# Folding six sums of squares on VectorE before TensorE adds them

**Profile.** One profiled execution on the slowest core, in us unless ns is written; L12 is line 12 of the kernel. 1 busy time (PEld: TensorE's weight loads), 2 busy tenths in 40 slices (PEclk: granted clock), 3 DMA queues, 4 the chain that ended last, 5 costly groups with the idle time before them and its releaser, 6 DMA issues. The chain is left out here.

```text
span 1590.2 us, 22019 instructions; the slowest of 8 cores (1563.9 to 1590.2 us)
## 1 busy us (share of the span) xinstructions
PE 1480.8 (93%) x9289; PEld 1418.3 (89%) x9289; DVE 644.1 (41%) x968; ACT 392.6 (25%) x627; POOL 507.5 (32%) x251
## 2 busy tenths in 40 slices
PE   5999999899889999999999999999999868887997
PEld 5999998899779999999999999999987755557996
DVE  4199797604674232332314223132356353212112
ACT  6234423533441212011121211212124222201001
POOL 6247873341634134141432414234234110000000
PEclk9888899999999999999999999999999989999998
DMA  5111110030202012020111202112110056028970
GB/s 165 54 41 41 40 54 27 26 84 1 56 12 67 27 54 66 29 67 28 54 50 34 78 17 64 34 47 69 39 40 14 1 177 240 2 69 262 303 240 14
DMA packets 119903, 110.69 MB, mean 70 GB/s; under 512 B 6968, under 2 KB 110229, under 8 KB 119421
## 3 DMA queue, kind: packets, MB, share of 16 engines
q1 hardware_dynamic: 119373, 104.02, 21.4%
q0 software_dynamic: 432, 5.24, 1.0%
HBM read 107.26 MB, written 1.99 MB: 69 GB/s over the span
## 5 line engine op out<-in xcount | busy, mean ns | idle before, releaser
L310 POOL TENSOR_TENSOR w_lo<-w_raw,w_hi 128x1024 fp32r<-128x1024 f32 x82 | 200.7, 2448 | 540.0 <-ACT w_hi L305 540.0
L63 PE MATMUL gate_bank<-operand_hi,w_hi 128*128 128x344 f32 (+1 forms) x560 | 181.4, 324 | 14.0 <-PEq L325 4.6
L64 PE MATMUL gate_bank<-operand_lo,w_hi 128*128 128x344 f32 (+1 forms) x560 | 181.5, 324 | 0.0
L65 PE MATMUL gate_bank<-operand_hi,w_lo 128*128 128x344 f32 (+1 forms) x560 | 181.0, 323 | 0.0
L63 PE MATMUL up_bank<-operand_hi,w_hi 128*128 128x344 f32 (+1 forms) x536 | 171.6, 320 | 3.0 <-DVE operand_lo L237 3.0
L64 PE MATMUL up_bank<-operand_lo,w_hi 128*128 128x344 f32 (+1 forms) x536 | 171.3, 320 | 0.0
L65 PE MATMUL up_bank<-operand_hi,w_lo 128*128 128x344 f32 (+1 forms) x536 | 170.9, 319 | 0.0
L63 PE MATMUL proj<-operand_hi,w_hi 128*128 128x344 f32 (+1 forms) x480 | 163.8, 341 | 1.7 <-PEq L325 1.7
L64 PE MATMUL proj<-operand_lo,w_hi 128*128 128x344 f32 (+1 forms) x480 | 162.7, 339 | 0.0
L65 PE MATMUL proj<-operand_hi,w_lo 128*128 128x344 f32 (+1 forms) x480 | 162.5, 338 | 0.0
L1468 DVE TENSOR_TENSOR summed<-summed,down_bank 128x344 f32<-128x344 f32 (+1 forms) x224 | 114.4, 511 | 96.3 <-PE down_bank L65 96.3
(11 more groups left out here) (369 smaller groups left out, 3023.3 us busy)
## 6 DMA issues: line engine op xcount, KB each, us to landing
w_raw<-in_w_ffn_gate SPq DMA_DIRECT2D x22, 512.0 KB, 3.9
w_raw<-in_w_ffn_up SPq DMA_DIRECT2D x22, 512.0 KB, 3.9
w_raw<-in_w_ffn_down SPq DMA_DIRECT2D x22, 512.0 KB, 3.7
w_gate<-in_w_ffn_gate SPq DMA_DIRECT2D x11, 1024.0 KB, 6.0
w_up<-in_w_ffn_up SPq DMA_DIRECT2D x11, 1024.0 KB, 8.6
w_down<-in_w_ffn_down SPq DMA_DIRECT2D x11, 1024.0 KB, 11.4
w_raw<-in_w_in_conv SPq DMA_DIRECT2D x20, 512.0 KB, 3.9
token_rows<-in_x_prompt SPq DMA_DIRECT2D x8, 512.0 KB, 6.9
```

Of the source, the lines that this page charges most:

```text
L63: pe.matmul(out, w_hi(k), x_hi(k), start=(k == 0), stop=False)
L64: pe.matmul(out, w_hi(k), x_lo(k), start=False, stop=False)
L65: mm = pe.matmul(out, w_lo(k), x_hi(k), start=False, stop=(k == chunks - 1))
L310: pool.tensor_tensor(self.c.w_lo[s][:], self.c.raw[r][:], self.c.w_hi[s][:].bitcast(F32), ALU.subtract).then_inc(self.lo_set, 1)
```

**Timings so far.**

| what | value |
|---|---|
| time, median of 3 runs (lowest to highest) | 1584.98 us (1579.22 to 1589.45) |
| time of the profiled execution; its span | 1592.04 us; 1590.2 us |
| TensorE matmul busy | 1480.8 us (93%) |
| VectorE busy | 644.1 us (41%) |
| ScalarE busy; GpSimd busy | 392.6 us (25%); 507.5 us (32%) |
| 1192 to 1212 us: TensorE busy, granted clock | 20.00 us, 1.00 is full: 0.96 |
| 1212 to 1232 us: TensorE busy, granted clock | 16.95 us, 1.00 |
| 1232 to 1252 us: TensorE busy, granted clock | 16.56 us, 0.83 |

**Computes.**

```python
def rmsnorm(x, g):
    xf = x.astype(jnp.float32)
    y = xf * lax.rsqrt(jnp.mean(xf * xf, axis=-1, keepdims=True) + RMS_EPS)
    return (y * g.astype(jnp.float32)).astype(x.dtype)

def swiglu_ffn(h, wg, wu, wd):
    return (jax.nn.silu(h @ wg) * (h @ wu)) @ wd
...
    for layer in range(DEPTH):
        hp = rmsnorm(yp, mix_pre_gain[layer])
...
        yp = yp + rmsnorm(op, mix_post_gain[layer])
        fp = swiglu_ffn(rmsnorm(yp, ffn_pre_gain[layer]), w_ffn_gate[layer], w_ffn_up[layer], w_ffn_down[layer])
        yp = yp + rmsnorm(fp, ffn_post_gain[layer])
```

**Change tried.**

`key_norm`, the object that holds the six units, is made with `folds=2` in place of `folds=0`.

```diff
-        key_norm = Norm(nc, ctx, c, "key0", units, space, gate_bank[0], summed)
+        key_norm = Norm(nc, ctx, c, "key0", units, space, gate_bank[0], summed, folds=2)
```

**Effect.** New time over old: 1.0077, so slower.

The kernel became slower: 1599.76 us (median of 20 runs) against 1589.78 us for the kernel before on the same chips (20 runs). The ratio is 1.0077, with a 95% interval of 1.0051 to 1.0103, so the loss is about 12 us and lies between 8 and 16 us. The medians are taken over all runs, a few of them disturbed; the ratio is taken from the undisturbed ones.

What follows compares the result with a forecast made beforehand. TensorE was taken as busy 93% of the run, alternating with VectorE in this stage. Early gains, unit 3's late sum and later returns were summed to minus 2 us, taken as minus 1: 1584 us, 8 in 10 between 1578 and 1591.

Steps and rivals of the forecast that it cites:

- about 10 us of idle there: TensorE ahead of unit 3's sum: its fold queues behind VectorE's subtraction ending at 1234.4 us, the sum being wanted at 1226.58.
- a total of minus 2 us, taken as minus 1: Net of the stage's gains and waits, minus 2 us, cut to minus 1 for a slower clock after the new idle.
- TensorE's list gets 21.5 us shorter, 3.6 us for each sum: Each norm sum on TensorE falls from 4.79 to 1.2 us; six units take 21.5 us off its list.
- A fold costs VectorE 2.5 us: Two additions on VectorE, about 1.6 and 0.9 us when undisturbed, 2.5 us per unit.
- its case for the other side: Slower end, about 1591 us, if idle leaves TensorE at half clock and GpSimd stretches folds to 3 us; over 1% slower: 0.03.
- The first units bring 1.3 us: At key tile 0, units 0 and 1 mostly save into a VectorE wait; unit 0's earlier reciprocal brings about 1.3 us.
- The sum of the late unit ends 5 us later: Unit 3's sum on TensorE, waiting for its queued fold, ends near 1236.5 in place of 1231.4 us.
- The last two units give back 7 us less a wait of 3: Behind unit 3, short sums of units 4 and 5 return about 7 us, less about 3 us waiting for the last fold.
- The slower clock takes a part: TensorE's clock drops after the new idle and takes part of the minus 2 us, leaving minus 1.
- the record of 0.62 us: A TensorE matmul after 3.44 us of idle took 0.62 us, twice the usual 0.32; cited as evidence of the slower clock.

**Why the prediction was wrong.**

Times here are counted in the stage in which the six norm units run, from ScalarE's first squaring of unit 0 to VectorE's multiplication of the own queries. They are medians over the eight cores where no core is named. The stage took 93.0 us before and 102.0 us after the change.

The main cause of the loss is the fold of one unit of six, unit 3, the first of the "late" norms. It stands in VectorE's list behind the subtraction for the third group, so on the slowest core it began 14.6 us after its squares were ready, and TensorE, which takes its list in order and had that sum next, waited 13.4 us for it. With this unit alone unfolded the stage took 94.1 us and the kernel's ratio to before was 0.9985 (0.9959 to 1.0012); with this unit alone folded the stage took 101.8 us, as long as with all six. With all six folded and this one fold moved ahead of that subtraction, it took 95.2 us.

The prediction had this mechanism and wrong sizes. It expected about 10 us of idle there, the sum of unit 3 to end 5 us later, 7 us given back behind it less a wait of 3 us, and a total of minus 2 us, taken as minus 1; the stage grew by 9.0 us. The step that failed is the lateness of that sum and what the later units return of it: the sum ended 10.3 us later, and only 1.3 us came back. The prediction's own terms were also added up wrongly: 5 less 7 plus 3 is plus 1, and the total of minus 2 leaves out the wait of 3 us that the prediction had named. Part of the miss is the starting point: the forecast of 1584 us stood on 1584.98 us, the median of three runs, and over 20 runs the kernel before took 1589.78 us. From the first number a loss of 12 us would still have come to 1597 us, above the range. Point by point:

- *TensorE's list gets 21.5 us shorter, 3.6 us for each sum.* This was too much. A sum of two chunks takes 1.3 us at full clock, but on the slowest core four of the six ran behind a wait at half clock and took 2.4 to 2.7 us. There the six sums together went from 28.6 to 13.0 us, which saves 15.6 us, and other matmuls gave 5.1 us of that back at a lower clock.
- *A fold costs VectorE 2.5 us.* It is right where GpSimd is quiet (2.49 to 2.50 us for three units). Beside GpSimd's work the other three took 4.53 to 5.76 us. When GpSimd's weight multiplications were held until the late fold was done, that fold took 2.49 instead of 5.76 us, the wait 10.1 instead of 13.4 us, and the stage 98.4 instead of 102.0 us. The prediction named such stretching, but only as its case for the other side, and with 3 us. The Trainium skill, GPSIMD Engine Reference, section 1 (Specifications), states that GpSimd's SBUF interfaces are shared with VectorE and contend with VectorE instructions that have two SBUF inputs. By that rule these additions, which have two, would suffer, and the trace agrees: 2.49 us against 5.76 us.
- *The first units bring 1.3 us.* At first they did: on six cores the root of unit 0 began 6.7 us after the first squaring, against 7.8 before. On the two slowest, cores 5 and 7, it came no earlier (7.9 and 8.0 us), since the wait of 2.1 us and a sum at half clock used up what the shorter sum saved. But the fold of unit 2 (4.5 us beside GpSimd's residual addition) stands ahead of the residual addition and the subtractions in VectorE's list and took more than that back: the subtraction for the third group ended 64.0 us after the first squaring, against 62.6 before, where the prediction had counted on 1.3 us earlier.
- *The sum of the late unit ends 5 us later.* It ended 10.3 us later (72.5 us after the first squaring, against 62.2). The prediction had counted from core 6, one of three cores on which this sum ended at 59.6 us before; by the times since the first squaring it put the end at 64.8 us. Of the nearly 8 us up to 72.5, about 2.7 are the late subtraction, 3.3 the stretched fold and 1.4 the sum at half clock.
- *The last two units give back 7 us less a wait of 3.* They gave back 1.3 us. The sum of unit 4 returned 3.5 us (the lag behind the kernel before fell from 10.3 to 6.8 us). The sum of unit 5 returned nothing: it came behind a wait of 3.2 us and ran at half clock on five cores, and the lag rose to 8.1 us, and to 9.0 at the end of the stage. The runs that changed only the fold of unit 3 in time (moved forward, or with GpSimd held back) returned 1.5 us behind that sum as well.
- *The slower clock takes a part.* That was right in kind, though the record of 0.62 us that the prediction took for it does not show it by itself: in the same trace the first record behind the sum of unit 3 took 0.58 us at full clock. The records behind the one of 0.62 us show it, at 0.49 us each. On core 5 the granted clock was 0.58 of full during the long wait, and 0.81 in the 15.2 us behind it: the matmul records there took 0.49 us at first and 0.32 us from 1236.1 us on. When the wait was filled with three repeated key tiles, the sum behind it took 1.39 instead of 2.63 us and the stage 100.4 instead of 102.0 us, so the clock behind this wait is worth about 1.6 us. The Trainium skill, TensorE: Matmul & The Clock Gate, Part 1, gives two clocks, 1.2 GHz when idle and 2.4 GHz when busy; the trace agrees, with matmul records 0.29 us apart right behind the wait and 0.16 us apart later.

The timing says 12 us (8 to 16) and the stage 9.0 us. The trace shows no difference behind the stage, and what lies between the two numbers is inside the interval of the timing; it was not pursued. That unit 3 alone carries the loss is shown by the stage, not by the times: with it alone folded the kernel's ratio to before was 1.0025 (0.9990 to 1.0059), a third of the 0.77% of all six, and with its fold moved forward 1.0040 (0.9991 to 1.0088). Both intervals are too wide to decide.

**What to carry to other kernels.**

When work moves from one engine to another, its price is not its duration alone. Ask when the new engine's list reaches it, against when the result is wanted: here one pair of additions, whose inputs lay ready 14.6 us before it began, made the stage 8.8 us longer by itself, and moving it forward by one line brought 6.8 of the 9.0 us back. Take the price of an operation from rows in which the neighbouring engines do what they will do there, and count a saving on an engine only as far as it will not idle, and slow down, in the gap that it leaves.

**What the runs showed of the hardware.**

The same two additions (128x1376 and 128x688, f32) took VectorE 2.49 us with GpSimd quiet, 4.57 us beside one GpSimd subtraction, 5.76 us beside its weight multiplications, and 6.66 us beside a residual addition and a split. The slowing is mutual: GpSimd's three multiplications took 9.27 us beside VectorE's subtraction and fold, 7.30 us where only the subtraction ran beside them (unit 3 unfolded), and 5.61 us when they ran after the fold. The prediction had allowed 3 us for a stretched fold.

The single instructions show how the times come about (timelines of VectorE and GpSimd after the change, core 5, one instruction to a line):

```profile
1222.60 3.57 POOL L292 TENSOR_TENSOR w_raw<-w_raw,params 128x1024 f32<-128x1024 f32 x1
1224.35 3.28 DVE L167 TENSOR_TENSOR ffn_squares<-ffn_squares 128x1376 f32<-128x1376 f32 x1
1226.14 3.24 POOL L292 TENSOR_TENSOR w_raw<-w_raw,params 128x1024 f32<-128x1024 f32 x1
1227.66 2.45 DVE L167 TENSOR_TENSOR ffn_squares<-ffn_squares 128x688 f32<-128x688 f32 x1
1229.34 2.53 POOL L292 TENSOR_TENSOR w_raw<-w_raw,params 128x1024 f32<-128x1024 f32 x1
```

With GpSimd held back until the fold was done, the two additions took 1.58 and 0.88 us and a multiplication 1.89 us. Here each ended 0.7 to 1.8 us after the other engine's instruction that was under way when it began, a little less than the time that it took alone. So in these rows the engines take turns, one whole instruction at a time, rather than both running slower.
